# The expert dots read the normed rows from PSUM; the fronts' products share four banks; tile 2's state updates come last

## The edit

The normed rows of a tile are copied into PSUM banks 4 and 5 (`XNP`) when its dots begin, and the dots read them there; before, both inputs of a dot lay in SBUF. The fronts' products, which went through six banks in the loop, go through four, and so do the transposes and choices of tile 0 ahead of it, which had eight. Many slots of the fronts are moved (not all are shown: those of tile 1 between slots 36 and 102 move by one to eleven slots, and its state updates now follow its attention product `pv`). Tile 2's state updates (`outer` on TensorE, `update` on VectorE), from slots 195 to 203, move behind its choices, to slots 240 to 258. ScalarE no longer waits for tile 0's dots before it writes tile 2's normed rows.

```diff
-UNIT_SLOT = [2, 5, 8, 12, 16, 20, 24, 27, 31, 34, 38, 42, 50, 56]
+UNIT_SLOT = [2, 5, 8, 12, 16, 20, 24, 27, 31, 34, 42, 45, 53, 60]
...
-    o += [("ot", 0), ("ss", 0)] + [("wo", 0, n) for n in range(2)] + [("x2", 0, g) for g in range(2)]
+    o += [("ot", 0), ("ss", 0)] + [("wo", 0, n) for n in range(2)]
+    loop_starts = len(o)
+    o += [("x2", 0, g) for g in range(2)]
...
     o += choices(0)
-    loop_starts = len(o)
...
-        b = n % 8 if n < LOOP_STARTS else (n - LOOP_STARTS) % 6
+        b = n % 8 if n < LOOP_STARTS else (n - LOOP_STARTS) % 4
...
-    return 128 * t + 16 * h - 22
+    return 128 * t + 16 * h - 20
...
-CHOICES = {0: -100, 1: 99, 2: 217}
+CHOICES = {0: -100, 1: 103, 2: 217}
...
-        bank = [ctx.enter_context(nc.psum_tensor(f"bank{b}", [P, 512], F32)) for b in range(8)]
+        PSUM = ctx.enter_context(nc.psum_tensor("PSUM", [P, 8 * 512], F32))
+        bank = [PSUM[:, b * 512:(b + 1) * 512] for b in range(8)]
+
+        XNP = PSUM[:, 4 * 512:6 * 512]
...
                 stored(act, ("wo", t, 1))
-                if t == 2:
-                    act.wait_ge(u_free, SLOTS)
...
                 for b in range(8):
-                    yield 59 + 2 * b
+                    yield 70 + b + b // 2
...
-                for b in range(4):
-                    yield 197 + b
-                    update(2, b)
                 yield 201
                 mix_a(2)
-                for b in range(4, 8):
-                    yield 199 + b
-                    update(2, b)
...
                 norm_h(2)
+                for b in range(8):
+                    yield 244 + 2 * b
+                    update(2, b)
...
             norm_h(0)
+            for b in (4, 5):
+                last = [name for n, name in enumerate(ORDER) if n < LOOP_STARTS and PLACE[name][0] == b][-1]
+                stored(dve, last)
+            own.done(v.tensor_copy(XNP, XN2[0]))
...
                 row = UBUF[n % RU]
+                if n and n % SLOTS == 0:
+                    own.done(v.tensor_copy(XNP, XN2[n // SLOTS]))
                 dve.wait_ge(u_got[n % RU], 16 * (n // RU + 1))
-                v.tensor_tensor_reduce(out=row, in0=row, in1=XN2[i // PH], scale=1.0, scalar=0.0,
+                v.tensor_tensor_reduce(out=row, in0=row, in1=XNP, scale=1.0, scalar=0.0,
                                        op0=ALU.mult, op1=ALU.add, accum_out=DOTS[:, i % 2, s:s + 1]).then_inc(u_free, 1)
...
-                for b in range(3):
-                    yield 195 + b
-                    outer(2, [b])
                 yield 198
                 squares(2)
-                for b in range(3, 8):
-                    yield 196 + b
-                    outer(2, [b])
...
                 yield from choices(2)
+                for b in range(8):
+                    yield 240 + 2 * b
+                    outer(2, [b])
```

More of the change, by code:

```diff
@@ L93, in product_order @@
     o += [("lg", 1, kv, g) for kv in range(2) for g in range(2)] + [unit_name(*UNITS[13])]
-    o += [("u", 1, b) for b in range(4)] + [("pt", 1, kv, g) for kv in range(2) for g in range(2)]
-    o += [("u", 1, 4), ("pv", 1)] + [("u", 1, b) for b in range(5, 8)] + [("ot", 1), ("wo", 1, 0), ("wo", 1, 1), ("ss", 1)]
+    o += [("pt", 1, kv, g) for kv in range(2) for g in range(2)] + [("pv", 1)] + [("u", 1, b) for b in range(8)]
+    o += [("ot", 1), ("wo", 1, 0), ("wo", 1, 1), ("ss", 1)]
     o += [("x2", 1, g) for g in range(2)] + choices(1)
@@ L98, in product_order @@
     o += [("lgs", b) for b in range(BD_)] + [("pts", b) for b in range(BD_)] + [("pvs",), ("ot", 2)]
-    o += [("u", 2, b) for b in range(3)] + [("ss", 2)] + [("u", 2, b) for b in range(3, 8)] + [("wo", 2, 0), ("wo", 2, 1)]
-    o += [("x2", 2, g) for g in range(2)] + choices(2)
+    o += [("ss", 2), ("wo", 2, 0), ("wo", 2, 1)] + [("x2", 2, g) for g in range(2)] + choices(2)
+    o += [("u", 2, b) for b in range(8)]
     return o, loop_starts
@@ L702, in trunk @@
                     out_unit(*UNITS[n])
-                yield 38
+                yield 39
+                exps(1)
+                yield 40
                 for par in range(2):
                     out_dots(1, par)
-                yield 39
-                exps(1)
                 for n in range(10, 13):
@@ L712, in trunk @@
                     for g in range(2):
-                        yield 56 + kv + g // 2
+                        yield 58 + 2 * kv + g
                         numerators(1, kv, g)
-                yield 59
+                yield 62
                 out_unit(*UNITS[13])
@@ L722, in trunk @@
                 copy_out(("pv", 1), MIXB, heads4)
-                yield 78
+                yield 84
                 square_o(1)
-                yield 81
+                yield 86
                 std_o(1)
-                yield 93
+                yield 97
                 square_h(1)
-                yield 98
+                yield 102
                 for g in range(2):
@@ L765, in trunk @@
                 for b in range(BD_):
-                    yield 162 + b
+                    yield 161 + b
                     nonlocal steps
@@ L773, in trunk @@
                 for b in range(BD_):
-                    yield 176 + b // 2
+                    yield 175 + b // 2
                     pb = take(act, ("pts", b))
@@ L1088, in trunk @@
                 for k in range(4):
-                    yield 40 + k
+                    yield 42 + k
                     scores(1, 2 * k, 2 * k + 2)
-                yield 44
+                yield 46
                 hidden(1)
                 for k in range(4):
-                    yield 44 + k
+                    yield 46 + k
                     pick(SCORE[:, 0:2 * P], 2)
-                yield 47
+                yield 49
                 keys(1)
-                yield 48
+                yield 50
                 penalty(1, SCORE[:, 0:2 * P])
-                yield 52
+                yield 53
                 end_keys(1)
-                yield 53
+                yield 54
                 inner(1)
@@ L1105, in trunk @@
                     for g in range(2):
-                        yield 55 + kv + g // 2
+                        yield 57 + 2 * kv
                         maxima(1, kv, g)
+                yield 62
+                normalise(1)
                 for b in range(8):
-                    yield 59 + 2 * b
+                    yield 70 + b + b // 2
                     if b == 0:
@@ L1113, in trunk @@
                     update(1, b)
-                    if b == 1:
-                        normalise(1)
-                yield 83
+                yield 88
                 mix_a(1)
                 for n in range(2):
-                    yield 91 + n
+                    yield 95 + n
                     add_wo(1, n)
-                yield 95
+                yield 99
                 norm_h(1)
@@ L1464, in trunk @@
                     unit(n)
-                yield 36
+                yield 38
                 index_dots(1)
@@ L1469, in trunk @@
                     unit(n)
-                yield 49
+                yield 51
                 keys_and_dots(1)
@@ L1475, in trunk @@
                     for g in range(2):
-                        yield 53 + kv
+                        yield 55 + 2 * kv
                         logits(1, kv, g)
@@ L1479, in trunk @@
                 unit(13)
-                for b in range(4):
-                    yield 57 + b
-                    outer(1, [b])
                 yield 64
@@ L1487, in trunk @@
                         turned(1, kv, g)
-                yield 65
-                outer(1, [4])
                 yield 68
                 values(1)
-                for b in range(5, 8):
-                    yield 64 + b
+                for b in range(8):
+                    yield 68 + b + b // 4
                     outer(1, [b])
+                yield 79
                 inner_out(1)
                 for n in range(4):
-                    yield (71, 72, 73, 75)[n]
+                    yield (79, 80, 80, 82)[n]
                     state_out(1, 2 * n)
@@ L1500, in trunk @@
                 for c in MIXED[0:4]:
-                    yield 72 + c
+                    yield 79 + c
                     mixed(1, c)
-                yield 80
+                yield 85
                 squares(1)
                 for c in MIXED[4:]:
-                    yield 87 + c
+                    yield 91 + c
                     mixed(1, c)
                 for g in range(2):
-                    yield 97
+                    yield 101
                     turned_h(1, g)
```

## The computation

```python
# one layer, D_MODEL 1024, f32: 256 prompt rows + 8 x 16 decode rows
xn = rmsnorm(x, norm1); z = xn @ w_in              # split into groups A and B
# group A: HGRN2 recurrence, blocks of 16 rows
S_new = S * exp(b_last)[..., None] + einsum('bshd,bshv->bhdv', k_end, vc)
o = att @ vc + q_t @ S
# group B: sparse attention, top-k keys of an indexer, softmax
h = x + concat(A, B) @ w_o
xn2 = rmsnorm(h, norm2)
# PEER: 8 heads, 16 of 16384 experts each
q = xn2 @ wq; s = q . subkeys                      # 2 x 128 scores a head
sv, si = top_k(s, 16)                              # per half
fv, fi = top_k(sv[0][:, None] + sv[1][None, :], 16)
eidx = expert indices; g = softmax(fv)
ue, ve = u[eidx], v[eidx]                          # gathered rows of 1024
act = gelu(einsum('nd,nhkd->nhk', xn2, ue))
y = h + einsum('nhk,nhkd->nd', g * act, ve)
```

## Where the time went without the edit

| | us |
|---|---|
| median of 3 runs | 1331.71 (1331.70 to 1337.94) |
| the profiled execution | 1321.82 |
| its span | 1319.8 |
| TensorE matmuls busy | 1107.1 (84%) |
| GpSimd busy | 842.0 (64%) |
| VectorE busy | 807.6 (61%) |
| ScalarE busy | 346.1 (26%) |

### One profiled run, no edit

One profiled execution on the slowest core, in us unless ns is written; L12 is line 12 of the kernel. 1 busy time (PEld: TensorE's weight loads), 2 busy tenths in 40 slices (PEclk: granted clock), 3 DMA queues, 4 the chain that ended last, 5 costly groups with the idle time before them and its releaser, 6 DMA issues. The chain is left out here.

```text
span 1319.8 us, 12581 instructions
## 1 busy us (share of the span) xinstructions
PE 1107.1 (84%) x3549; PEld 549.1 (42%) x3549; DVE 807.6 (61%) x2012; ACT 346.1 (26%) x783; POOL 842.0 (64%) x774
## 2 busy tenths in 40 slices
PE   6978997999997898877888899887767776777788
PEld 3775663665643553332344444532222222222233
DVE  1542878686757578399755667377646664664430
ACT  3521212523331233231321213222112121221111
POOL 0000557576777767758776557777777777777763
PEclk9987998999999999989999999999999999999999
DMA  8834599999999999989999989999999999999996
GB/s 356 318 128 168 180 393 360 373 341 345 389 382 406 407 402 410 410 293 340 391 373 394 370 313 400 410 406 385 380 366 393 397 388 369 369 368 371 395 387 236
DMA packets 126356, 470.68 MB, mean 357 GB/s; under 512 B 14664, under 2 KB 17744, under 8 KB 124112
## 3 DMA queue, kind: packets, MB, share of 16 engines
q0 software_dynamic: 110592, 402.70, 79.8%
q1 hardware_dynamic: 15696, 67.19, 13.0%
HBM read 465.34 MB, written 4.42 MB: 356 GB/s over the span
## 5 line engine op out<-in xcount | busy, mean ns | idle before, releaser
L1645 PE MATMUL bank<-UV,DIAG 128*128 128x512 f32 x1536 | 752.2, 622 | 173.2 <-DMA UV<-in_p_v,EIDX 164.4
L1239 DVE CUSTOM_DVE_ANT_0 UV<-UV,XW 128x1024 f32<-128x1024 f32 x384 | 465.8, 1223 | 263.3 <-DMA UV<-in_p_u,EIDX 258.9
L502 POOL DMA_INDIRECT UV<-in_p_u,EIDX x384 | 422.2, 1099 | 283.9 <-DVE EIDX L1055 140.7
L510 POOL DMA_INDIRECT UV<-in_p_v,EIDX x384 | 419.0, 1091 | 180.7 <-issue 83.0
L1645 PEld LDWEIGHTS bank<-UV,DIAG 128*128 128x128 f32 x1536 | 274.8, 193 | 589.3 <-DMA UV<-in_p_v,EIDX 344.6
L841 ACT ACTIVATE DIAG<-CST,WGT 128x128 f32<-128x128 f32 x384 | 152.1, 400 | 777.0 <-PE bank L1645 773.8
L1278 PE MATMUL bank<-WR,XW 128*128 128x512 f32 (+1 forms) x128 | 50.6, 555 | 0.0
L1287 PE MATMUL bank<-XW,WR 128*128 128x256 f32 x192 | 42.3, 379 | 0.0
L1287 PEld LDWEIGHTS bank<-XW,WR 128*128 128x128 f32 x192 | 36.6, 191 | 6.7 <-issue 1.9
L1278 PEld LDWEIGHTS bank<-WR,XW 128*128 128x128 f32 x128 | 24.2, 191 | 25.1 <-issue 22.4
L1233 DVE TENSOR_TENSOR WGT<-GELU,GATE 128x16 f32<-128x16 f32 x24 | 4.3, 177 | 48.3 <-ACT GELU L833 48.3
(11 more groups left out here) (218 smaller groups left out, 853.1 us busy)
## 6 DMA issues: line engine op xcount, KB each, us to landing
UV<-in_p_u,EIDX POOLq DMA_INDIRECT x384, 6.7
UV<-in_p_v,EIDX POOLq DMA_INDIRECT x384, 6.6
WR<-in_p_wq SPq DMA_DIRECT2D x10, 512.0 KB, 7.1
UV<-in_w_B SPq DMA_DIRECT2D x2, 2048.0 KB, 12.4
UV<-in_w_o SPq DMA_DIRECT2D x2, 2048.0 KB, 8.6
UV<-in_p_wq SPq DMA_DIRECT2D x2, 2048.0 KB, 7.7
WR<-in_w_B SPq DMA_DIRECT2D x2, 2048.0 KB, 9.8
XW<-in_w_o SPq DMA_DIRECT2D x8, 512.0 KB, 6.9
```

Of the source, the lines that this page charges most:

```text
L502: nc.gpsimd.indirect_dma_start(UBUF[n % RU], None, a["p_u"], bass.IndirectOffsetOnAxis(EIDX[:, n:n + 1], 0)).then_inc(u_got[n % RU], 16)
L510: nc.gpsimd.indirect_dma_start(VBUF[n % RV], None, a["p_v"], bass.IndirectOffsetOnAxis(EIDX[:, n:n + 1], 0)).then_inc(v_got[n % RV], 16)
L1239: v.tensor_tensor_reduce(out=row, in0=row, in1=XN2[i // PH], scale=1.0, scalar=0.0, op0=ALU.mult, op1=ALU.add, accum_out=DOTS[:, i % 2, s: ...
L1645: ins = mm(bank[6 + k][:, :], DIAG[:, n % ND, :], VBUF[n % RV][:, k * 512:(k + 1) * 512], start=False, stop=False)
```

## Expected

The prediction took GpSimd's gathers to set the pace in the steady part of the loop, with the transfers the limit after the change. Its sum was 1331.7 - 24 - 5 - 5 + 3 = about 1301 us, range 1282 to 1322.

## Measured

Run time went down by 4.9%.

| | before | after |
|---|---|---|
| median of 10 runs, us | 1328.62 (1321.45 to 1337.94) | 1263.00 (1260.77 to 1268.58) |
| ratio after / before | | 0.9509 (95%: 0.9483 to 0.9534) |
| the profiled execution, us | 1321.82 | 1263.95 |
| its span, us | 1319.8 | 1261.8 |
| GpSimd busy, us | 842.0 | 732.3 |

A forecast was written before the change was run, and what follows sets the result against it.

The forecast's parts named there:

- The steady part after 860 us: Loop from 860 to 1230 us: gathers stop waiting for dots, transfers become the limit, 7% of 370 us, 24 us gained.
- Before 860 the transfers are mostly full already: Loop before 860 us: transfers mostly full already, or VectorE and TensorE short, so only 5 us gained.
- Tile 2's state updates moved away: Stretch from 740 us, where the DMA share falls to 0.81: moving these updates relieves it, some 5 us gained.
- Four banks in place of six: Fronts' products in the loop: where one waits for a bank, the weighted sums wait behind it, 3 us lost.
- The dots stay at about 1.23 us: VectorE's dots in the loop: their own length should stay near 1.23 us with one input in PSUM.
- The way to be slower: Gathers do not wait for dots; banks stall TensorE half a microsecond on some 60 products: about 1357 us; slower by over 0.5%: 0.05.

## Review

### Why the prediction was right in its mechanism and wrong in its size

The main cause: before the change a gather that GpSimd began to make while VectorE was in a dot with both inputs in SBUF stood until that dot was over. Such gathers took 1.26 us on the mean and up to 1.99, all others 0.96. With the second input in PSUM they take 0.94. With only that input put back in SBUF the kernel took 1310.8 us in place of 1263.0: some 50 of the 65 us. It is not something peculiar to the dot: with 104 plain VectorE products added to the changed kernel, the 69 gathers begun inside one took 1.09 us when both its inputs lay in SBUF, and the 58 of the kernel with one of them in PSUM took 0.94. The Trainium skill, "SBUF — State Buffer", section "Who interferes with whom", says that a VectorE instruction with two SBUF inputs contends with a GpSimd instruction that reads SBUF. The runs agree, for the making of these gathers: 1.25 us for one begun with 0.45 us of an added product to go, 0.94 us with one of its inputs in PSUM. On the making of descriptors the same section infers the opposite, that a `tensor_tensor` does not hold it up; for these gathers the 1.09 us against 0.94 decide.

The steps, one by one. The lead at a slot is how much earlier the changed kernel starts the dot of that slot; the loop has 384 slots.

- **The steady part after 860 us, 24 us expected: right in its mechanism, somewhat too large.** It went by GpSimd being full, with 73 gathers in 100 us at 1.07 us of making and 0.30 us of issue each, and by the transfers being able to do 409 GB/s. The 100 us from 930 now carry 410 GB/s in place of 380. With only the dots' input put back in SBUF, the dots are 30.4 us behind the changed kernel at slot 240, which the kernel before reached at 874 us, and 48.3 behind at the last slot: 17.9 us belong to this part. The lead over the kernel before grows by 20.0 us there.
- **"Before 860 the transfers are mostly full already", 5 us expected: this is the step that failed.** They were not full. From 200 to 860 us the kernel before moved 376 GB/s on the mean, and 409 is what it can do; 660 us x (1 - 376/409) is 53 us to be had, an estimate. The dots' input alone brought some 30 of them: with it put back in SBUF the dot of slot 192 starts 28.8 us later and that of slot 240 30.4. The prediction counted the gathers' wait only after 860 us and put the weak stretches ahead of it down to VectorE and TensorE being short, without a row that showed it. But where VectorE is densest the wait is longest: from 580 to 600 us, with VectorE 97% busy, gathers took 1.39 us, because GpSimd and VectorE fell into step: one gather of 1.87 us and 0.30 us of issue for every dot, and a dot every 2.17 us. With the input in PSUM VectorE is as busy (96%) and 15 gathers go in 20 us in place of 12.
- **Tile 2's state updates moved away, 5 us expected: right in kind, too small.** The lead grows from 22.6 to 38.9 us between slots 192 and 208, and 4 us go back between slots 240 and 256, where the updates now are. With only them put back early the kernel took 1273.1 us in place of 1263.0, 10 us more by the medians and 16 by the ratios to the kernel before. With them early TensorE was busy without a gap from 730 to 770 us, and the transfers fell to 246 GB/s for 20 us. I read one 20 us window with a DMA share of 0.81; the weak stretch was 40 us long, since the next 20 us had 0.82.
- **Four banks in place of six, 3 us lost expected: too small.** With the dots' input back in SBUF and the state updates back early, so that only the banks and the new slots were left, the kernel was slower than before by 1.0% (0.6 to 1.4), about 13 us, or 10 by the medians. A new wait of 10.5 us of VectorE for ScalarE stands in its trace, where the order of the program points to the new slots and not the banks; what the wait costs and how the 10 to 13 us divide was not measured.
- **The dots stay at about 1.23 us: right**, 1.217 us.
- **The way to be slower, gathers that do not wait for the dots and TensorE stalled for its banks,** did not come: the gathers did wait, and the cost of banks and slots was 10 to 13 us and not 30.

The sum by the ratios, in the order of undoing: 13 us lost to banks and slots, 62 won by the operand, 16 won by the late updates, makes 65. The prediction had 3 for the banks, 29 for the operand (24 and 5) and 5 for the updates. The parts are not independent: the operand is worth 62 us with the updates early and 51 with them late, each known to some 7 us, so either order of counting is a choice.

### What to carry to other kernels

Where GpSimd issues gathers beside a busy VectorE, sort the DMA_INDIRECT rows by whether they begin inside a VectorE operation with two SBUF inputs; if those are the long ones, moving an operand that many operations share to PSUM can pay: here it was worth some 50 us for two banks. Size such a wait in each stretch and not by its mean: two engines with fixed periods can fall into step, and then every gather pays (here 12 gathers in 20 us in place of 15). A wait of this kind costs time only where GpSimd is otherwise full, so compare its busy time plus issue with the window, and the GB/s with the best stretch, before counting it.

### What the runs showed of the hardware that was not expected

- The hold-up shows one way only. Before the change 299 dots began inside a gather and took 1.223 us on the mean, and the 85 others 1.222. The same section of the Trainium skill ("SBUF — State Buffer", "Who interferes with whom") would have the one that issues first block the other, either way round; these numbers show only the gather waiting.
- The wait is not quite the rest of the operation: a gather takes about 0.81 us plus what was left of the VectorE operation (1.87 us with 1.06 left, 1.25 with 0.45), and 0.94 to 0.97 us when about 0.15 us or less is left and no other such operation follows at once.
- What is left of the wait comes from other VectorE operations with two SBUF inputs. All the time of the 768 gathers beyond 0.94 us each adds up to about 120 us before the change and 10 after; the longest gather after it, 2.87 us, stands behind a 128x2048 product.
- A gather made sooner takes longer to land: the median time of the `u` gathers from issue to landing rose from 6.7 to 10.8 us. That they now queue for the transfers, which run at 409 to 410 GB/s, fits this but was not shown by itself.
